# A hybrid decoder layer on eight cores: rounding split blocks seven steps ahead, and B's weights first

### What does this kernel compute?

```python
proj = x @ w_in                                # x: (tokens, 2048), w_in: (2048, 16448)
z, xbc, dt_raw, pool_in, gate_raw = jnp.split(proj, IN_SPLITS, axis=-1)
xbc, new_conv = causal_dwconv(xbc, s_conv, conv_w, conv_b)     # 4 taps
xs, bm, cm = jnp.split(jax.nn.silu(xbc), ...)
dt = jax.nn.softplus(dt_raw + dt_bias)
y, new_ssm = ssd_scan(xs, dt, -jnp.exp(a_log), bm, cm, s_ssm)  # state-space scan, 8 groups
y = gated_rmsnorm(y + d_skip[:, None] * xs, z, norm_w)
y_b, new_pool = pool_mix(pool_in, s_pool, ...)                 # trailing means, w_pool
g_a, g_b = jnp.split(jax.nn.sigmoid(gate_raw + b_gate), 2, axis=-1)
x1 = layer_norm(ALPHA * x + (g_a * (y @ w_br) + g_b * y_b) @ w_out, ...)
h, new_ffn = causal_dwconv(x1 @ w_up, s_ffn, fconv_w, fconv_b) # 3 taps, D_FF 5504
hg, hv = jnp.split(h, 2, axis=-1)
x2 = layer_norm(ALPHA * x1 + (jax.nn.silu(hg) * hv) @ w_down, ...)
```

### What does the change do?

- The first run holds the B slab alone: its four blocks follow dt directly, and c joins the light blocks of the second run, seven of which come ahead of that run's first split block.
- From the second split slab on, a split step is rounded and subtracted up to 7 steps ahead of its turn (not before the step that last used its `w_high` buffer has passed).
- Emptying the four banks stands one step behind the slab's end, the convolution of tile t at 2 + 2t behind it; before, both stood at the second split step of the next slab.
- The stages of dt stand at earlier steps, and the load of the state behind load 12 (before, behind load 5).
- VectorE clears `slab_copy` first, and TensorE does 8 multiplications of it before its first step.

```diff
+LEAD = 7
+WARM = 8
 RUNS = (
-    (B_SLAB, (("c", 0), ("c", 1))),
-    (X_SLAB, (("z", 0), ("gate", 0))),
+    (B_SLAB, ()),
+    (X_SLAB, (("c", 0), ("c", 1), ("z", 0), ("gate", 0))),
...
+    if _i == X_SLAB:
+        BLOCKS.extend(_light[:7])
+        _light = _light[7:]
...
+ROUND_AT = {}
+for _k, _s in enumerate(SPLIT_STEPS[1:], 1):
+    _lead = LEAD if _s > LAST["slab", SPLIT_SLABS[0]] else 0
+    ROUND_AT.setdefault(max(_s - _lead, SPLIT_STEPS[max(_k - HIGHS, 0)] + 1), []).append(_s)
...
-    x_to_back=2, dt_bias=2, dt_exponentials=3, dt_ratio=3, dt_series=3, dt_series_end=6, dt_steps=6, fold_rows=10,
-    conv_rows=7, dt_turned=10, dt_per_token=12, dt_sums=14, decay_to_end=16, dt_per_channel=18,
+    x_to_back=2, dt_bias=2, dt_exponentials=3, dt_ratio=3, dt_series=3, dt_series_end=4, dt_steps=5, fold_rows=9,
+    conv_rows=6, dt_turned=7, dt_per_token=8, dt_sums=8, decay_to_end=9, dt_per_channel=9,
...
-        spread = 1 if begin["turn"] - begin["first"] < 10 else 2
         for t in range(WIDE // P):
-            put("act", begin["first"], "evacuate", n, t)
-            put("dve", begin["first"] + t * spread, "convolve", n, t)
-        put("pool", begin["first"], "save_rows", n)
+            put("act", begin["end"] + 1, "evacuate", n, t)
+            put("dve", begin["end"] + 2 + 2 * t, "convolve", n, t)
+        put("pool", begin["end"] + 3, "save_rows", n)
         if SLABS[n][1] >= B_SLAB:
-            put("act", begin["first"] + 4 * spread, "silu_b", n)
+            put("act", begin["end"] + 11, "silu_b", n)
...
-            put("act", summed + 5, "silu_c", i)
+            put("act", summed + 2, "silu_c", i)
...
+            for n in range(6, 13):
+                load(n)
             sp.dma_start(state, A["state"]).then_inc(st_in, 16)
-            for n in range(6, len(LOADS)):
+            for n in range(13, len(LOADS)):
...
+            pe.wait_ge(idle_clear, 1)
+            for _ in range(WARM):
+                pe.matmul(turned[:, :], slab_sb[:, 1, 0:P], slab_sb[:, 0], start=True, stop=True)
...
-                if s < N_STEPS and SPLIT[s]:
-                    round_high(s)
+                for r in ROUND_AT.get(s, ()):
+                    round_high(r)
...
+            dve.memset(slab_sb, 0.0).then_inc(idle_clear, 1)
...
-                if s < N_STEPS and SPLIT[s]:
-                    low_part(s)
+                for r in ROUND_AT.get(s, ()):
+                    low_part(r)
```

More of the change, by code:

```diff
@@ L506, in bass_hybrid_layer @@
                              "ln_sd", "ln_rstd", "ln_dve", "ln_pool"))
-        acc_clear, fold_ready = sem("acc_clear"), sem("fold_ready")
+        acc_clear, fold_ready, idle_clear = sem("acc_clear"), sem("fold_ready"), sem("idle_clear")
         pool_placed, pool_saved, frows_ready, fconv, fsilu, fh_ready, stored = (
@@ L1434, in _ @@
                      "ffn_convolve": ffn_convolve}
+            low_part(0)
             for s in range(END):
-                if s < N_STEPS and SPLIT[s]:
-                    low_part(s)
+                for r in ROUND_AT.get(s, ()):
+                    low_part(r)
                 stages_after("pool", table, s)
```

### What does the profiler show before the change?

The page is one execution under the profiler, slowest core; times in us unless marked ns, Lnnn a source line. Parts: engine busy times, 40 slices in busy tenths (PEclk is TensorE's granted clock), DMA queues, the critical chain, the costliest instruction groups (busy, mean ns, idle before and its releaser), DMA issues.

```text
span 1054.8 us, 13687 instructions; the slowest of 8 cores (1045.6 to 1054.8 us)
## 1 busy us (share of the span) xinstructions
PE 842.4 (80%) x5622; PEld 440.6 (42%) x5622; DVE 290.1 (28%) x593; ACT 236.7 (22%) x376; POOL 294.6 (28%) x456
## 2 busy tenths in 40 slices
PE   5699899998998999999997966766666666666664
PEld 5476666666666666656662311211111111111111
DVE  5442425354615343433334403000000000000012
ACT  3133415242523342234242000100000000000000
POOL 1245243534423524254323001222322222300000
PEclk9999899999999999999998998999999999999998
DMA  8999779998898799998999999999999999999998
GB/s 270 339 345 316 247 260 311 327 297 272 288 330 252 261 325 312 323 345 278 321 322 296 343 346 338 341 343 344 334 341 344 343 330 349 344 339 327 334 338 323
DMA packets 47662, 335.86 MB, mean 318 GB/s; under 512 B 5296, under 2 KB 6384, under 8 KB 8048
## 3 DMA queue, kind: packets, MB, share of 16 engines
q1 hardware_dynamic: 47600, 334.98, 94.6%
HBM read 329.90 MB, written 5.06 MB: 318 GB/s over the span
## 4 chain that ended last, share of the span: by engine, by line
DMA 42%; PE 37%; POOL 6%; issue 5%; DVE 4%; ACT 4%; SPq 1%; ACTq 0%; POOLq 0%; DVEq 0%
DMA w_raw<-in_weights 42%; PE acc L673 16%; PE grp L684 6%; PE grp L685 6%; PE grp L686 6%; PE turned L705 1%; ACT w_high L837 1%; POOL state_c L1374 1%; POOL state_s L1372 1%; POOL x_dt_end L1351 1%; ACT x L869 1%; DVE w_low L983 1%; POOL state_add L1371 1%; POOL state_s L1369 1%; ACT conv_in L868 1%
## 5 line engine op out<-in xcount | busy, mean ns | idle before, releaser
L673 PE MATMUL acc<-w_raw,x 128*36 128x512 f32 (+1 forms) x704 | 171.4, 603 | 85.2 <-DMA w_raw<-in_weights 80.7
L684 PE MATMUL grp<-x_pack,w_high 128*128 128x258 f32 x640 | 192.3, 300 | 33.8 <-DVE w_low L983 21.6
L685 PE MATMUL grp<-x_pack,w_high 128*128 128x258 f32 x640 | 188.2, 294 | 0.0
L1303 POOL TENSOR_TENSOR w_low<-w_raw,w_high 128x384 fp32r<-128x384 f32 x81 | 115.5, 1443 | 255.7 <-ACT w_high L837 255.7
L686 PE MATMUL grp<-x_pack,w_low 128*128 128x258 f32 x640 | 186.2, 291 | 0.0
L673 PE MATMUL acc<-w_raw,x_back 128*50 128x512 f32 x704 | 162.1, 596 | 1.9 <-DMA w_raw<-in_weights 1.9
L684 PEld LDWEIGHTS grp<-x_pack,w_high 128*128 128x128 f32 x640 | 126.9, 198 | 64.7 <-DVE w_low L983 39.9
L686 PEld LDWEIGHTS grp<-x_pack,w_low 128*128 128x128 f32 x640 | 128.6, 201 | 0.0
L685 PEld LDWEIGHTS grp<-x_pack,w_high 128*128 128x128 f32 x640 | 127.8, 200 | 0.0
L673 PE MATMUL acc<-w_raw,hidden 128*36 128x512 f32 x344 | 86.2, 610 | 46.2 <-DMA w_raw<-in_weights 46.1
L673 PEld LDWEIGHTS acc<-w_raw,x 128*36 128x36 f32 x704 | 34.6, 115 | 202.1 <-DMA w_raw<-in_weights 149.8
(11 more groups left out here) (207 smaller groups left out, 695.4 us busy)
## 6 DMA issues: line engine op xcount, KB each, us to landing
w_raw<-in_weights SPq DMA_DIRECT2D x306, 1024.0 KB, 12.6
w_raw<-in_weights SPq DMA_DIRECT2D x3, 768.0 KB, 19.5
x_raw<-in_x SPq DMA_DIRECT2D x4, 516.0 KB, 9.9
state_s<-in_state SPq DMA_DIRECT2D x1, 2048.0 KB, 27.8
out_ssm_p<-state_p SPq DMA_DIRECT2D x1, 2048.0 KB, 22.1
out_ssm_s<-state_s SPq DMA_DIRECT2D x1, 2048.0 KB, 24.3
w_raw<-in_weights SPq DMA_DIRECT2D x2, 512.0 KB, 11.4
constants<-in_constants SPq DMA_DIRECT2D x1, 396.0 KB, 15.7
```

Of the source, the lines that this page charges most:

```text
L673: ins = pe.matmul(acc_of(n)[at:at + slab_tokens(n), 0:cols], standing(kind, i, k), raw[:, place_of(s), j * cols:(j + 1) * cols], start=k < ...
L684: pe.matmul(out, whi[:, SPLITS[s] % HIGHS, c], x_pack[:, k, 0, :], start=first, stop=False)
L685: pe.matmul(out, whi[:, SPLITS[s] % HIGHS, c], x_pack[:, k, 1, :], start=False, stop=False)
L1303: pool.tensor_tensor(wlo[:, place_of(s), part], raw[:, place_of(s), part], whi[:, SPLITS[s] % HIGHS, part].bitcast(F32), ALU.subtract).the ...
```

### How fast was the old version?

| What | Value |
| --- | --- |
| median of 3 runs (lowest, highest) | 1061.31 us (1059.97, 1113.07) |
| the profiled execution: its own time; span of its slowest core | 1056.93 us; 1054.8 us |
| busy share of the span: PE, DVE, ACT, POOL | 80%, 28%, 22%, 28% |
| moved by DMA over the span | 335.86 MB, mean 318 GB/s |
| PE busy in 0 to 30, 30 to 60, 60 to 90, 90 to 120 us | 17.60, 21.78, 28.73, 26.64 us |
| PE busy in 120 to 200, 300 to 400, 400 to 500, 500 to 560 us | 77.65, 93.04, 93.48, 55.18 us |
| DMA share in those four | 0.84, 0.89, 0.93, 0.97 |
| PE busy and DMA share in 700 to 1054 us | 228.54 us, 0.99 |
| chain that ended last | DMA 42%, PE 37%, POOL 6%, issue 5%, DVE 4%, ACT 4% |

### What did the forecast say?

The weights' stream sets the end, with TensorE the limit up to about 600 us. Savings of 20 us from 120 to 600 us and 8 us before that make 28 us, giving 1033 us, between 1018 and 1053.

### Did it help?

New time over old: 0.990, so faster.

| What | Before | After |
| --- | --- | --- |
| median of 19 runs (lowest, highest), us | 1061.95 (1059.03, 1113.07) | 1049.41 (1045.09, 1062.34) |
| ratio after to before, 95% interval | | 0.990 (0.9879 to 0.9922) |
| profiled execution: its time; span of its slowest core, us | 1056.93; 1054.8 | 1046.04; 1044.3 |
| mean span of the eight cores, us | 1052.2 | 1038.2 |
| to `state_p` of the first group written by ScalarE, mean of the cores, us | 144.2 | 145.7 |

The change is faster by 1.0%, 12.5 us between the medians. The span went down by 14.0 us in the mean of the cores and the transfers' idle time by 13.9: whatever TensorE gains, it is the idle time taken from the stream of weights that counts. In some executions a few cores have a lower granted clock than the rest, so the experiments are compared by spans of the other cores, called undisturbed.

The account below looks back on a forecast made before the run.

Parts of the forecast that it names:

- 28 forecast: Whole kernel: 28 us saved, 20 us of waits from 120 to 600 us and 8 us up to 120 us.
- Both forecast terms: The two savings counted: 20 us of TensorE's waits from 120 to 600 us, and 8 us up to 120 us.
- one put at nothing, Nothing for a better clock: Granted clock: no gain counted, as it was already 1.00 in 200 to 300 us.
- What bounds the kernel: TensorE limits up to about 600 us, transfers after; TensorE's gains count while transfers have idle time to give.
- The start, 8 us: Up to 120 us: 8 us of 6.8 + 3.4 us saved, B blocks feeding TensorE while light ones land.
- The runs, 20 of 22 us of waits: 120 to 600 us: seven steps' lead and emptying during light steps remove 20 of 22 us of TensorE's waits.
- the waits named: TensorE's waits from 120 to 600 us: 14.8 + 1.4 us for split weights, 6.1 us for banks to be emptied.
- the strongest way to the other side: ScalarE queues for late blocks, delaying copies, exponentials and emptying; 22 us returned and some 6 us more give 1067 us.
- The wait for x stays and the zeros count for nothing: Up to 120 us: the 11.9 us for splitting x stay; zeros fall into that wait, nothing counted.
- Emptying early as a term of its own, 6 us: 120 to 600 us: banks emptied while light steps run, against 6.1 us of TensorE's waits, within the 22 us.

### Why was the prediction half right?

The main cause of the measured outcome: rounding ahead and emptying the banks early took 15.8 us from the runs (404.6 to 388.8 us between the first group and the last split multiplication; either without the other made the kernel slower than before), and taking B first, with the moves of the state's load and of dt's stages, gave back what the other parts saved in the start (144.2 us before, 145.7 after, 137.5 with the old order put back). So 14.0 us of span and 12.5 us of the median were left of 28 forecast. Both forecast terms were off, and one put at nothing was not nothing. That 1049 us lies inside the range named, 1018 to 1053 us, is no credit to the sum.

- *What bounds the kernel* (the stream of weights sets the end, TensorE the pace up to about 600 us, and what TensorE gains counts as far as the transfers have idle time to give): right. The transfers' idle time fell by 13.9 us a core and the span by 14.0; in the faster variants the two agree within some 4 us.
- *The start, 8 us, because B's blocks give TensorE work while the light ones land*: wrong, and the step that failed first. Four split blocks hold four of the ring's seven places while TensorE works through them: between 26 and 50 us only three weight loads were issued. The transfers lost 5.6 us in 40 to 60 us (shares of 0.68 and 0.87 in the two halves on the slowest core), and from 60 to 70 us TensorE was busy only 4.14 of 10 us. With the old order put back, and with it the state's load and dt's stages, the first group came 8.2 us earlier (137.5 us) and the kernel took 1039.5 us, against 1049.4. How much of this is the later load of the state alone stays open.
- *The runs, 20 of 22 us of waits, because a lead of seven steps puts the rounding behind work already landed*: the waits named did go, but the reason was wrong and the term too large. ScalarE stood 149.3 us for landings against 3.7 before, and copies and exponentials behind it came late, for 14.1 us of TensorE's waits where 1.5 had been. TensorE's idle time in the stage fell by 12.1 us only (23.7 to 11.6). That is the trade which the prediction had named as the strongest way to the other side; it was real, in part. With a lead of four alone ScalarE stood 39.8 us, TensorE's idle time in the stage was 1.5 us, and the stage took 374.2 us, 30.4 less than before.
- *Nothing for a better clock, since it is already 1.00 in 200 to 300 us*: wrong, a term put at nothing from one stretch. On the same core the granted clock was 0.97 in 400 to 500 us, and over the whole stage the mean of the cores was 0.981 before, 0.995 after and 1.00 with a lead of four. TensorE's busy time in the stage went with it: 380.9, 377.2 and 372.7 us. So 3.7 of the 15.8 us, and 8.2 of the 30.4, are not waits at all.
- *The wait for x stays and the zeros count for nothing*: as forecast. The first multiplication of x starts at 11.6 us against 11.5, and the granted clock of the first 30 us was 1.00 both times. No run took the zeros away alone.
- *Emptying early as a term of its own, 6 us*: the parts are not terms of a sum, since ScalarE and VectorE serve both. With the old emptying and the lead kept, the kernel took 1103.9 us, because ScalarE waits for landings in front of the emptying; with no lead and the emptying kept, undisturbed cores spanned 1068.3 to 1074.5 us, against 1038.2 in the mean after, and 15.1 us of TensorE's waits stood behind convolutions which the early emptying puts ahead of VectorE's subtractions.

The size that was forecast was there to be had, and more: the old order with a lead of four took 1021.8 us, 0.965 of before.

### What carries over to other kernels?

Work done ahead on an engine that takes its stages in order must not wait for data that has only just been asked for: count how far the transfers really are ahead, and keep the lead shorter than that, since everything else in that queue waits too (here seven steps cost and four did not; no other lead but none at all was tried). Before heavy blocks are put first to feed the slower engine, count the places of the ring that they hold; while they are worked off the stream can stand still, and where the stream sets the end, that time is not made good. What a wait costs is not only the wait: compare the granted clock of the whole stage, not of one stretch. Parts of a change that share a queue are tried together and apart before they are added up.

### What was not expected of the hardware?

An idle stretch of TensorE cost more than itself: behind 5.9 us of waiting at 61 to 67 us the granted clock was 0.68 of full speed in 60 to 70 us (a mix of the levels 1.2 and 2.4 GHz); with the old order, where TensorE did not stop there, it was 1.00. That kernel had its own falls earlier, behind shorter waits: 0.83 in 30 to 40 us behind one of 3.2 us, and 0.87 in 50 to 60 us behind one of 3.0. In the kernel with the old emptying, whose TensorE stopped 40.4 us for banks in the runs, all eight cores were granted 0.951 to 0.959 over the whole span, against 0.967 to 0.981 before.
